# Prompt attention of a one-core decoder layer: from one loop whose turns meet at their ends to unrolled steps with leads and lags

**Profiler page.** How to read it: one execution, slowest core, us unless ns; L and a number is a source line. 1 busy time by engine, 2 the same in 40 slices (tenths; PEclk the granted TensorE clock), 3 DMA queues, 4 the chain that set the end, 5 groups by cost and what they waited for, 6 DMA issues and landing times. The chain is left out here.

```text
span 3931.6 us, 67200 instructions
## 1 busy us (share of the span) xinstructions
PE 3663.1 (93%) x26056; PEld 3578.7 (91%) x26056; DVE 2530.1 (64%) x3144; ACT 1267.5 (32%) x1329; POOL 1840.4 (47%) x1210
## 2 busy tenths in 40 slices
PE   8999766579998999999999999999999999999995
PEld 8999755359998999999999999999999999999995
DVE  4222155434556999344446888888887888888886
ACT  4111044213333444444433333333332233333322
POOL 1100132201204999988753555455555555555451
PEclk9999967669999999999999999999999999999997
DMA  7222111325545665555657888888888888888877
GB/s 277 99 108 77 53 35 34 94 89 199 186 160 179 199 204 192 190 209 216 230 197 286 316 311 306 309 311 310 308 311 298 313 313 313 306 311 309 313 287 251
DMA packets 258506, 885.47 MB, mean 225 GB/s; under 512 B 27455, under 2 KB 110015, under 8 KB 181264
## 3 DMA queue, kind: packets, MB, share of 16 engines
q1 hardware_dynamic: 189168, 579.28, 42.6%
q0 software_dynamic: 50064, 285.56, 18.7%
q10 hardware_dynamic: 19152, 18.96, 1.4%
HBM read 818.34 MB, written 65.31 MB: 225 GB/s over the span
## 5 line engine op out<-in xcount | busy, mean ns | idle before, releaser
L1850 POOL DMA_INDIRECT fetched<-in_v,at x256 | 521.1, 2035 | 630.2 <-DVE total L1967 572.6
L1967 DVE SCALAR_TENSOR_TENSOR total<-fetched,coef_s,total 128x2048 f32<-128x2048 f32 x256 | 600.4, 2346 | 78.8 <-issue 64.8
L2035 PE MATMUL bank<-coef_hi,act_hi 128*128 128x320 f32 x2048 | 633.8, 309 | 13.5 <-DVE coef_lo L1954 7.4
L2035 PE MATMUL bank<-coef_lo,act_hi 128*128 128x320 f32 x2048 | 632.3, 309 | 0.0
L2035 PE MATMUL bank<-coef_hi,act_lo 128*128 128x320 f32 x2048 | 632.2, 309 | 0.0
L1854 POOL DMA_INDIRECT hot_s<-hot_scratch,at x256 | 409.4, 1599 | 243.7 <-DVE coef_s L1960 167.0
L100 PE MATMUL bank<-act_hi,other_hi 128*128 128x320 f32 (+1 forms) x1408 | 430.2, 306 | 7.2 <-DVE other_lo L411 7.2
L100 PE MATMUL bank<-act_hi,first_hi 128*128 128x320 f32 (+1 forms) x1392 | 425.1, 305 | 11.6 <-DVE first_lo L411 7.2
L100 PE MATMUL bank<-act_lo,other_hi 128*128 128x320 f32 (+1 forms) x1408 | 429.9, 305 | 0.0
L100 PE MATMUL bank<-act_hi,other_lo 128*128 128x320 f32 (+1 forms) x1408 | 429.8, 305 | 0.0
L100 PE MATMUL bank<-act_lo,first_hi 128*128 128x320 f32 (+1 forms) x1392 | 424.8, 305 | 0.0
(11 more groups left out here) (378 smaller groups left out, 9138.8 us busy)
## 6 DMA issues: line engine op xcount, KB each, us to landing
raw_v<-in_v SPq DMA_DIRECT2D x128, 1024.0 KB, 6.8
first_raw<-in_u_t SPq DMA_DIRECT2D x107, 1024.0 KB, 5.1
other_raw<-in_u_t SPq DMA_DIRECT2D x106, 1024.0 KB, 5.3
rt_raw<-in_u_t SPq DMA_DIRECT2D x43, 1024.0 KB, 5.1
gates_scratch<-rt_space SPq DMA_DIRECT2D x5, 4096.0 KB, 12.2
gates<-gates_scratch SPq DMA_DIRECT2D x64, 320.0 KB, 7.4
space<-in_w_in SPq DMA_DIRECT2D x7, 2496.0 KB, 10.1
other_raw<-in_w_out SPq DMA_DIRECT2D x16, 1024.0 KB, 5.0
```

Source lines behind the costliest of these rows:

```text
L1850: pool.indirect_dma_start(fetched[:, k % 2, :], None, c.d.v, bass.IndirectOffsetOnAxis(ap=at[:, s, k:k + 1], axis=0)).then_inc(fetched_her ...
L1967: dve.scalar_tensor_tensor(out=total[:, :], in0=fetched[:, k % 2, :], scalar=coef_s[:, k:k + 1], in1=total[:, :], op0=ALU.mult, op1=ALU.ad ...
L2035: last = pe.matmul(c.bank[:, 4 + m, 0:DENSE], v_chunk(a, q % 2, r, m), coef[z][:, r, :], start=(r == 0 and n == 0), stop=(r == ROWS - 1 an ...
```

**Starting point.**

| what | us |
| --- | --- |
| kernel before, median of 3 runs | 3930.46 (3930.32 to 3936.21) |
| the profiled execution | 3933.28 |
| its span on the core | 3931.6 |
| TensorE matmul busy in the span | 3663.1 (93%) |
| VectorE busy | 2530.1 (64%) |
| ScalarE busy | 1267.5 (32%) |
| GpSimd busy | 1840.4 (47%) |

**Computes.**

```python
def gla_chunked(q, k, v, log_a):                     # chunks of 64 tokens
    b = jnp.cumsum(log_a, axis=3)
    q_t, k_t, k_e = q * jnp.exp(b), k * jnp.exp(-b), k * jnp.exp(b_last - b)
    a_intra = jnp.where(causal, jnp.einsum('bhncd,bhnsd->bhncs', q_t, k_t), 0.0)
    o_intra = jnp.einsum('bhncs,bhnsv->bhncv', a_intra, v)
    d_state = jnp.einsum('bhncd,bhncv->bhndv', k_e, v)
    ...                                              # scan: s = decay * s + d_state, s_in = s before
    o_inter = jnp.einsum('bhncd,bhndv->bhncv', q_t, s_in)

def gla_output(o, r, g_norm):
    o = o * lax.rsqrt(jnp.mean(o * o, axis=-1, keepdims=True) + EPS) * g_norm
    return o.reshape(B, S, GLA_WIDTH) * jax.nn.silu(r)

def swa_prompt(q, k, v, sinks):                      # blocks of 128 queries, keys of this and the last block
    s = jnp.einsum('bnqkgd,bnskd->bnkgqs', qb, kk) * (hd ** -0.5)
    p = sink_softmax(s, mask, sink)
    o = jnp.einsum('bnkgqs,bnskd->bnqkgd', p, vv)
```

**Modification.** Prompt attention gets its own function, `attend_prompt`. The sample keeps `attend`. What is new in it:

- The four turns are unrolled in Python. There is no wait at the end of a turn; each engine runs over steps from -1 to 4, and in a step each piece of work belongs to turn step-1, step or step+1.
- The window attention is cut into two halves of 8 heads per turn (`j = 2 * i + g`), and rotates over banks 5 to 7. The linear attention uses banks 0 to 4.
- The tile's projected row is in four buffers with loads of their own. Keys, values and rotation tables of all turns are held at once, so nothing is copied from the current to the previous place.
- The output gate is one Silu on ScalarE; before, it was an exponential on ScalarE, an add and a reciprocal on VectorE and a product on GpSimd. The product for the decayed keys goes from VectorE to GpSimd.

The diff, cut to its core:

```diff
+def attend_prompt(nc, c):
...
+        qg, kg, log1 = eb, enb, mag
+        cur_qk, cur_v, cur_r, cur_s = (sb("cur_" + x, [P, n]) for x, n in (("qk", V0), ("v", R0 - V0), ("r", SQ0 - R0), ("s", SV0 - SQ0)))
...
+        ke = ebd
...
+        k_t = sb("k_t", [P, KV, (turns + 1) * WINDOW])
+        v_all = sb("v_all", [P, turns + 1, KV * HD])
+        scores = sb("scores", [P, KV, HEADS, KW])
...
+        probs_t = sb("probs_t", [P, KV, HEADS, 2, P])
...
+        def turn(i):
+            return range(max(i, 0), min(i + 1, turns))
+        Q, K, S, PROB, MIX = 0, 1, 2, 6, 10
+        USES = 11
+        def swa_bank(j, use):
+            order = use if j == 0 and use < PROB else PROB + USES * (j - (use < PROB)) + use
+            return c.bank[:, 5 + order % 3, :]
+        def score_at(j, h):
+            return swa_bank(j, S + h // 4 * 2 + h % 2)[:, h // 2 % 2 * KW:(h // 2 % 2 + 1) * KW]
+        gate_bank, tri_bank, suf_bank, ind_bank, inner_bank = (c.bank[:, n, :] for n in (4, 4, 2, 3, 4))
...
+        @block.gpsimd
+        def _(pool):
...
+            def decayed_keys(i):
+                wait(pool, exps_ready, i, 3)
+                pool.tensor_tensor(ke[:, :], cur_qk[:, K0:V0], ebd[:, :], ALU.mult).then_inc(ke_ready, 1)
+            def weigh(j):
+                wait(pool, inverted, j)
+                g = j % KV
+                for n in range(2):
+                    heads_at = slice(n * HEADS // 2, (n + 1) * HEADS // 2)
+                    pool.tensor_tensor(scores[:, g, heads_at, :], scores[:, g, heads_at, :],
+                                       st[:, 5, g, heads_at].unsqueeze(2).broadcast_to([P, HEADS // 2, KW]), ALU.mult).then_inc(weighted, 1)
+            for step in range(0, turns + 1):
+                for i in turn(step - 1):
+                    decayed_keys(i)
+                    weigh(2 * i)
+                for i in turn(step):
+                    rope(i, range(0, 3))
+                    rope(i, range(3, 6))
+                for i in turn(step - 1):
+                    weigh(2 * i + 1)
+        @block.scalar
+        def _(act):
...
+            def score_exps(j, begin, end):
+                g = j % KV
+                wait(act, negated, j)
+                for h in range(begin, end):
+                    act.activation(scores[:, g, h, :], scores[:, g, h, :], ACT.Exp, bias=st[:, 2, g, h:h + 1],
+                                   accum_out=st[:, 3, g, h:h + 1]).then_inc(exped, 1)
+            def output_gates(i):
+                wait(act, r_here, i)
+                act.activation(silu[:, :], cur_r[:, :], ACT.Silu).then_inc(silu_ready, 1)
...
+            for step in range(-1, turns + 1):
+                for i in turn(step - 1):
+                    gla_hi(i)
+                    swa_hi(2 * i + 1)
+                for i in turn(step):
+                    queries(2 * i + 1)
+                    score_exps(2 * i, 4, 8)
+                    sink_exps(2 * i)
+                    keys_turned(i)
+                    output_gates(i)
+                    move_even_probs(2 * i)
+                    score_exps(2 * i + 1, 0, 8)
+                    sink_exps(2 * i + 1)
+                    squares(i)
+                for i in turn(step + 1):
+                    gate_exp(i)
+                for i in turn(step):
+                    swa_hi(2 * i)
+                for i in turn(step + 1):
+                    queries(2 * i)
+                    gate_log(i)
+                for i in turn(step):
+                    roots(i)
+                    move_even_probs(2 * i + 1)
+                for i in turn(step + 1):
+                    score_exps(2 * i, 0, 4)
+                    decays(i)
+        @block.vector
+        def _(dve):
...
+            def gates(i):
+                wait(dve, exps_ready, i, 2)
+                dve.scalar_tensor_tensor(out=qg[:, :], in0=cur_qk[:, Q0:K0], scalar=DK ** -0.5, in1=eb[:, :],
+                                         op0=ALU.mult, op1=ALU.mult).then_inc(gated, 1)
+                dve.tensor_tensor(kg[:, :], cur_qk[:, K0:V0], enb[:, :], ALU.mult).then_inc(gated, 1)
+            def new_state(i, n):
+                wait(dve, grown, i, n + 1)
+                if n == 0:
+                    wait(dve, exps_ready, i)
+                else:
+                    wait(dve, o_ready, i)
+                for h in range(GLA_HEADS):
+                    last = dve.scalar_tensor_tensor(out=state[:, 1 - n, h, :], in0=state[:, n, h, :], scalar=decay[:, h, n:n + 1],
+                                                    in1=grown_at(h), op0=ALU.mult, op1=ALU.add)
+                last.then_inc(state_ready, 1)
...
+            for step in range(-1, turns + 1):
+                for i in turn(step):
+                    keys(2 * i)
+                    move_scores(2 * i, 0, 4)
+                    move_scores(2 * i, 4, 8)
+                    gate_logs(i)
+                    tops(2 * i)
+                for i in turn(step - 1):
+                    norms(i)
+                    move_odd_probs(2 * i + 1)
+                for i in turn(step):
+                    gates(i)
+                for i in turn(step - 1):
+                    gla_lo(i)
+                    swa_lo(2 * i + 1)
+                for i in turn(step):
+                    keys(2 * i + 1)
+                    queries_turned(i)
+                    move_scores(2 * i + 1, 0, 4)
+                    totals(2 * i)
+                    move_scores(2 * i + 1, 4, 8)
+                    mask_inner(i)
+                    new_state(i, 0)
+                    tops(2 * i + 1)
+                    move_odd_probs(2 * i)
+                for i in turn(step + 1):
+                    gate_in(i)
+                    gate_mags(i)
+                for i in turn(step):
+                    totals(2 * i + 1)
+                    new_state(i, 1)
+                    means(i)
+                    swa_lo(2 * i)
+        @block.tensor
+        def _(pe):
...
+            def sums(i):
+                wait(pe, log_a_ready, i)
+                pe.matmul(tri_bank, tri[:, :], log_a[:, :], start=True, stop=True)
+                if i:
+                    wait(pe, o_normed, i - 1)
+                pe.matmul(suf_bank, suf[:, :], log_a[:, :], start=True, stop=True)
+                for h in range(GLA_HEADS):
+                    last = pe.matmul(ind_bank[:, h * NC:(h + 1) * NC], log_a[:, h * DK:(h + 1) * DK], ind[:, :], start=True, stop=True)
+                last.then_inc(sums_ready, 1)
+            def turn_gated(i):
+                if i:
+                    wait(pe, gla_split, i - 1)
+                for bank, x, n in ((0, qg, 1), (1, kg, 2)):
+                    wait(pe, gated, i, n)
+                    for h in range(GLA_HEADS):
+                        last = pe.transpose(c.bank[:, bank, h * T:(h + 1) * T], x[:, h * DK:(h + 1) * DK], ident[:, :])
+                    last.then_inc(gated_turned, 1)
+            def outputs(i):
+                wait(pe, inner_masked, i)
+                wait(pe, state_ready, i, 1)
+                wait(pe, exps_ready, i)
+                for h in range(GLA_HEADS):
+                    pe.matmul(o_at(h), inner[:, h, :], cur_v[:, h * DV:(h + 1) * DV], start=True, stop=False)
+                    for n in range(NC):
+                        last = pe.matmul(o_at(h), q_spread[:, h, n * T:(n + 1) * T], state[:, n, h, :], start=False, stop=(n == NC - 1))
+                last.then_inc(o_ready, 1)
+            def score(j):
+                g = j % KV
+                if j == 1:
+                    wait(pe, score_moved, 0)
+                elif j >= 2:
+                    wait(pe, swa_split, j - 2)
+                wait(pe, q_t_ready, j)
+                wait(pe, k_t_ready, j)
+                for h in range(HEADS):
+                    if h == 5:
+                        wait(pe, score_moved, j, 2)
+                    par = h % 2
+                    rows = slice(par * HD, (par + 1) * HD)
+                    last = pe.matmul(score_at(j, h), q_t[rows, (HEADS * g + h) // 2, :], k_t[rows, g, j // KV * WINDOW:j // KV * WINDOW + KW],
+                                     start=True, stop=True)
+                    if h % 4 == 3:
+                        last.then_inc(scored, 1)
+            def turn_probs(j):
+                g = j % KV
+                last_j = j == halves - 1
+                for n in range(4):
+                    wait(pe, weighted, j, n // 2 + 1)
+                    if n < 3:
+                        if not last_j:
+                            wait(pe, score_moved, j + 1, 2 * n + 4)
+                        elif n == 2:
+                            wait(pe, swa_split, j - 1)
+                    else:
+                        wait(pe, p_even, j, 1)
+                    for a in range(2):
+                        for b in range(2):
+                            last = pe.transpose(swa_bank(j, PROB + n)[:, (2 * a + b) * P:(2 * a + b + 1) * P],
```

(29 more changed lines are left out.)

319 lines of the change are left out of this document (added).

**Effect.** New time over old: 0.9828, so faster.

The kernel after takes 3865.45 us (median of 3 runs, 3858.99 to 3869.05), the kernel before 3930.46 us (3930.32 to 3936.21). The ratio is 0.9828, with a 95% interval of 0.9803 to 0.9852: 65 us less. It is faster than the predicted range of 3868 to 3910 us, and the gain is half as large again as the 42 us that were forecast. The traced execution of after spans 3857.3 us against 3931.6, a difference of 74.3 us; it is the fastest of the three runs, 6 us under their median. What follows on where the time went is taken from these two traces.

A forecast was written before the change was run, and what follows sets the result against it. Handovers inside a prompt attention turn were taken as the bound. TensorE's 41 us plus 4 of waits make 45; four turns plus 20 make 200 us against 243, some 42 less: 3888 us, between 3868 and 3910.

The forecast's parts named there:

- handovers inside a turn: Prompt attention: handovers, neither bandwidth nor one engine, bind it; some 17 us of each 58.4 us turn are TensorE idle.
- 41 us of TensorE in a turn: Prompt attention: TensorE's arithmetic stays as it is, so its busy time of 41 us sets each new turn.
- a busier TensorE's higher clock: Prompt attention: granted clock 0.67 to 0.76; a busier TensorE may be granted more and gain some microseconds.
- Four microseconds of short waits: Each prompt attention turn: about 4 us beside TensorE's 41, for three rotating banks and state handovers between VectorE and TensorE.
- Twenty microseconds to fill and drain: Prompt attention: about 20 us for rotation, first scores and first gate sums, added to four turns of 45 us.
- Output gate off VectorE: Prompt attention: the gate's add and reciprocal (6.55 us) and one product leave VectorE, which keeps about 25 us a turn.
- One more table switch of ScalarE: Prompt attention: Silu needs one more table switch a turn, for which ScalarE, at 25 us, has room.
- Nothing changes behind the stage, and TensorE's next work follows directly: Behind prompt attention: nothing changes and TensorE's work follows directly, so the gain of some 42 us reaches the end.
- The way to the other side: Prompt attention: in-order queues hold each other up, turns take 60 us or more, kernel about 3945 us; slower's chance 0.04.

**Why the prediction was wrong: direction right, gain too small.**

**The main cause of the 65 us** is the order of the work: with every piece running ahead of or behind its turn, TensorE finds something to do while the other engines work. Its idle time in prompt attention fell from 74.8 to 31.9 us, and because it is kept busy its granted clock stays up (0.87 over the stage against 0.70), so that its unchanged 868 matmuls take 138.65 us instead of 168.07. With the same new code but each turn finished before the next, the kernel took 3943.3 us, more than the 3930.95 of the kernel before beside it.

**What bounds the stage.** The prediction read handovers inside a turn as the bound, with some 17 us of TensorE idle in a turn of 58.4. That was right for the 43.0 us of idle time that went: the new order takes the stage from 242.9 to 170.5 us, and without it nothing is gained. It priced only the idle time, and almost nothing for the low clock that went with the same handovers.

**The term that failed: 41 us of TensorE in a turn.** The prediction took TensorE's busy time of the old kernel, 41.3 us a turn, as the new turn's floor, since its arithmetic stays the same. That busy time was measured at a granted clock of 0.67 to 0.76, and the low clock went with the very waits that the change removes. In the three later turns of the new kernel TensorE is busy 31.0, 32.6 and 32.3 us at 1.00, 0.95 and 0.95. The prediction did name a busier TensorE's higher clock, but as "some microseconds" that misplaced waits might take back; over the stage it is 29.4 us. That the clock is worth time was shown by itself: with transposes that nothing reads put into the idle times of the old kernel, its own matmuls took 147.7 us instead of 168.1 in the trace, and the kernel 3917.72 us instead of 3930.95 by the medians. The clock's two levels are seen in the kernel before as well. Four stretches of one turn (stretch, length, busy time of PE, PEld, DVE, ACT, POOL with instruction counts, granted clock, DMA share, GB/s):

```profile
566.50:570.50 4.00, 1.56 (x9) 0.68 (x6) 3.44 (x20) 0.00 (x0) 3.37 (x4) 1.00 0.00 0
570.50:574.50 4.00, 1.74 (x11) 1.17 (x9) 0.55 (x1) 1.65 (x4) 0.00 (x0) 0.99 0.00 0
574.50:578.50 4.00, 3.08 (x13) 2.68 (x14) 2.83 (x8) 1.79 (x6) 0.00 (x0) 0.50 0.32 85
578.50:582.50 4.00, 4.00 (x15) 3.40 (x16) 0.69 (x1) 4.00 (x17) 0.00 (x0) 0.50 0.12 48
```

TensorE was idle more than half of the first two and had the full 2.4 GHz; in the two behind them, where it had work, it ran at 0.50, which is 1.2 GHz. The Trainium skill, page "TensorE: Matmul & The Clock Gate", section "What's actually happening", says that the throttled state is the default and that activity releases it. The kernel with the added transposes agrees: the clock of its stage is 0.81 against 0.70.

**Four microseconds of short waits.** The prediction gave a turn so much beside TensorE's busy time. That was nearly right: TensorE's idle time in the new kernel's later turns is 5.1 us on average (37.0 - 32.0).

**Twenty microseconds to fill and drain.** The prediction added these to four turns. Nearly right: the stage is 170.5 us, less four turns of 37.0, which leaves 22.5 us. With 32.0 in place of 41 and the other two terms as they were, the sum would have been 4 x 36 + 20 = 164 us in place of the predicted 200 and the measured 170.5. Both this size and that of the short waits were estimates with no row behind them, so that they came out near is in part luck.

**Output gate off VectorE.** The prediction listed it as a relief that leaves VectorE some 25 us a turn; the trace has 27.0 and 26.9 us in the first two of the later turns. In the old order it relieves nothing: with Silu alone the kernel took 3932.32 us, ratio 1.0009 (0.9999 to 1.0018). In the new order it counts: with the old gate put back alone the kernel took 3883.76 us, 18 us more than the change, with turns of 45.1 us. VectorE's in-order queue then holds up the copy for the next gate logits, TensorE waits 4.99 us there, and runs at 0.52 of the clock for the 9 us behind it. So work that a long turn hid is exposed once the turn is short.

**One more table switch of ScalarE.** The prediction said that Silu needs it and that there is room. Both are right: a later turn has five table loads where it had four, and ScalarE is busy 26.8 us of it. The load ahead of Silu takes 1.28 us; the activation ahead of it ends at 550.57 us, the load starts at 550.59, and the next activation starts at 551.88. The Trainium skill, page "ScalarE: Activation LUTs", section "What ACT_TABLE_LOAD costs", gives about 1283 ns for the load, which the trace confirms, and about 2.66 us for every switch with a drain; no such drain is seen on either side of this load, and the measurement decides.

**Nothing changes behind the stage, and TensorE's next work follows directly.** Not quite. In the kernel before TensorE began the sample's attention 14.2 us after the stage, behind the stores of the results and the sample's loads. The stores of keys and values now leave 47 us before the stage ends, and the state's 10 us before, which takes 5.7 us out of the way to the sample's attention. The wait ahead of the sample's first matmul is 8.6, 8.7 and 8.9 us in the three traced kernels with the early stores, and 14.3 us in the two with late stores and no added transposes. The remainder of the kernel is 7.0 us longer in the trace of after. The two other kernels traced with the new function had 3196.3 us (the old order) and 3192.5 (the old gate), the two with the old function 3190.4 (Silu) and 3186.2 (added transposes). All three with the new function lie above the three with the old one. But each is a single execution, and 21 whole runs of the kernel before spread over 16 us (3923.08 to 3938.84). Nothing was run to find a cause, and whether there is one stays open.

**The way to the other side**, in-order queues that hold each other up until a turn takes 60 us, did not come true for the order that was chosen. With the old output gate put back into it the mechanism is seen in small, with 8 us a turn for one badly placed piece. The new code with each turn finished before the next has turns of 61.4 us, but TensorE waits less there than before (68.1 us in the stage against 74.8) and is busy longer (185.6 against 168.1), so more waiting is not what makes it slower than the kernel before.

**What to carry to other kernels.**

A busy time read from a stage full of waits is not a floor: look at the clock beside it, and work out the busy time at the clock that the engine may have once the waits are gone. In proportion, 41.3 us a turn at a mean of 0.70 make some 30 us at 0.97, by an estimate from the two traces; 32.0 were measured. Removing waits and unloading an engine are worth different things in different orders: try the reordering first, then ask again which engine's queue is tight, since work that was hidden before may now set the turn. Stores of final results can leave the end of a stage as soon as their data is ready; here that was 5.7 us.

**What the runs showed of the hardware that was not expected.**

Useless matmuls made a kernel faster: in the kernel before, 50 transposes a turn in TensorE's idle times whose results nothing reads, 24.06 us of work in the stage, took 13 us off the kernel.

The low clock can also come where TensorE hardly waits. The 32 matmuls that mix the first half's values took 2 us in the first turn of the new kernel, but 3.6 in the next two and 2 again in the last. Busy times of these three stretches (columns as above):

```profile
530.50:532.50 2.00, 2.00 (x34) 1.83 (x34) 1.81 (x5) 0.24 (x1) 2.00 (x2) 1.00 0.44 63
...
566.70:570.20 3.50, 3.50 (x34) 3.17 (x33) 1.80 (x5) 0.24 (x1) 3.50 (x2) 0.52 0.68 199
...
604.30:607.90 3.60, 3.60 (x34) 3.27 (x33) 1.81 (x5) 0.23 (x1) 3.60 (x2) 0.53 0.64 178
```

TensorE was fully busy in all three, and the longest wait in the 9 us ahead of the second was 0.37 us. It costs about 1.6 us in each of these two turns. The bandwidth of the DMA was higher in the slow ones, but that alone does not explain them. In the first part of the second stretch the clock was low with little traffic, and in the first turn the clock stayed at 1.00 through a burst of 267 GB/s:

```profile
566.70:568.40 1.70, 1.70 (x19) 1.70 (x20) 1.62 (x5) 0.24 (x1) 1.70 (x1) 0.55 0.40 39
568.40:570.20 1.80, 1.80 (x19) 1.47 (x16) 0.18 (x2) 0.00 (x0) 1.80 (x2) 0.50 0.95 351
...
530.90:534.90 4.00, 2.99 (x41) 2.62 (x38) 2.39 (x7) 2.35 (x3) 3.32 (x2) 1.00 0.80 267
```

What brings the low clock on there was not tried.
